# One shared ring of eight send slots, a new order of steps, and bulk loads begun at three places in a spectral convolution kernel

## Chip, cores and metric

The kernel runs on all 8 cores of one Trainium2 chip. Every core computes its own eighth of the tokens at the ends of the program and all channels of what can't be cut by tokens. The metric is the device time in microseconds of the slowest core.

## What is computed

One layer of a hybrid backbone on 2048 latent tokens and 128 context tokens, 1024 channels, all in f32. The part that matters here is the second of its two token mixers, two long convolutions done with FFTs:

```python
def fft_long_conv(u, k_f, bias):
    L = u.shape[1]
    U = jnp.fft.rfft(u, n=2 * L, axis=1)
    y = jnp.fft.irfft(U * k_f[None], n=2 * L, axis=1)[:, :L]
    return y + u * bias.astype(jnp.float32)
...
    k_f = hyena_filter_fft(x.shape[1], p['hf_w1'], p['hf_b1'], p['hf_w2'], p['hf_b2'], p['hf_w3'], p['hf_freq'])
    z = x1 * fft_long_conv(v, k_f[:, 0], p['hy_bias'][0])
    z = x2 * fft_long_conv(z, k_f[:, 1], p['hy_bias'][1])
```

Before it come the input projection and a gated linear recurrence (function `in_proj`), after it the output projection and a gated feed-forward (function `tail`).

## The kernel before

Function `hyena` works through the 512 channels of the convolutions in 4 tiles of 128 (`ct`), each with 2 convolutions (`order`): 8 turns, numbered 0 to 7. A turn convolves one tile with a filter spectrum, and beside it prepares the filter spectrum of the next turn. Each FFT of length 4096 is done as 64 by 64 in matrix products with tables, in two stages; between the stages the data must change sides (from one index on the partitions to the other), and that is done by an exchange through DRAM: ScalarE copies a block out of PSUM into a send slot, SyncE stores the slot to DRAM (`_send`) and loads it back in the other arrangement (`_fetch`), two steps later (`FETCH_LAG`).

All work is cut into steps, and their order is written out by hand in four strings, `START` (before turn 0), `FIRST` (turn 0), `BOTH` (turns 1 to 6) and `LAST` (turn 7). Every engine walks through the same strings in order and does its own share of each step, so a step's place in the string is its place in the queue of every engine that has to do with it. `moved` adds the `_send` and `_fetch` entries behind each first-stage step. The letters:

- the convolution: r `turn_rows` (4 steps, transposes, L1323), f `first` (8, first stage, L1331, two at a time on TensorE; copy into the send slot L1471), s `second` (8, second stage, L1342; ScalarE copies halves out, L1486 and L1487, GpSimd multiplies, L1539, VectorE multiplies and adds, L1572 and L1576), b `back1` (8, L1350, copy L1490), p `turn_pairs` (8, L1358, copy L1502), k `back2` (4, L1366; VectorE L1587, GpSimd L1555).
- the next turn's filter: t `taps` (8, L1376, VectorE L1599), g `f_first` (8, L1380, copy into the send slot L1477), h `f_second` (8, L1388; ScalarE L1495 and L1496, VectorE L1606 and L1607), H the same steps h4 to h7 when they are done one turn late.
- a and A: 4 parts per turn of a modulation product (L1440 with a load of its weights issued by ScalarE at L1524, L1444). C0 to C4: the context tokens' small convolution.
- bulk loads issued by ScalarE (function `loads`): L0 the first turn's, M0 stores a finished tile and loads gates, M1 loads the next v or the next filter inputs.

Slots: the convolution's exchange has 4 send slots (`sent`), the filter's another 4 (`f_sent`), each of 128 partitions by 512 f32, 256 KB. ScalarE's copy of step j waits until the send of step j - 4 out of the same slot has landed; SyncE's fetch of step j waits for send j. In the start, SyncE's fetch for g0 waits for stores of the stage before as well.

TensorE waits at s0 until all 8 fetches of the convolution's exchange have landed (`spectrum_loaded`) and at h0 until all 8 of the filter's have (`f_spectrum_loaded`). PSUM has 4 banks for the convolution's steps and 3 for the filter's, each taken in turn in the order of the strings. The taps have 2 buffers: VectorE's part of t_j waits for g_(j-2).

The first turn's bulk loads are issued in one step L0, which stands behind g7: the `back1` table, the gates of tile 0, and two parts of the modulation weights.

Of the kernel before, what the change touches and what calls it, by code (L numbers as in the profile page):

```python
# [13 lines left out]
P = 128  # L14
# [1056 lines left out]
def moved(stages, *names):  # L1071

    out = []
    for stage, j in stages:
        out.append((stage, j))
        if stage in names:
# [16 lines left out]
          "M1": "bulk_last", "L0": "load_tables"}  # L1093


def in_order(text):
# [26 lines left out]
def hyena(nc, sem, d, keep, finished):  # L1123


    with ExitStack() as ctx:
# [14 lines left out]
        sent = sb("hy_sent", [P, 4, 4, P])  # L1141
# [6 lines left out]
        f_sent = sb("f_sent", [P, 4, 4, P])  # L1148
# [14 lines left out]
        sent_done = [sem(f"hy_sent{i}_done") for i in range(4)]  # L1163
        f_sent_done = [sem(f"f_sent{i}_done") for i in range(4)]
# [29 lines left out]

        def sends_before(stage, j, turn, f_turn):

            return (f_turn if stage == "f_first" else turn) * 2 + j // 4

        with nc.Block() as block:
# [56 lines left out]
            def _(sp):  # L1256
                def batch(stage, j, ct, order, turn, f_turn):
                    if stage == "first_fetch":
                        sp.wait_ge(sent_done[j % 4], sends_before("first", j, turn, f_turn) * 16 + 16)
                        sp.dma_start(spectrum[SLOT_ROWS[j]:P:8], across(d["swap_first"][j])).then_inc(spectrum_loaded, 16)  # L1260
                    elif stage == "f_first_fetch":
# [7 lines left out]
                        sp.wait_ge(f_sent_done[j % 4], sends_before("f_first", j, turn, f_turn) * 16 + 16)  # L1269
# [1133 lines left out]
```

## Time and profile before

| | us |
|---|---|
| median of 3 runs | 1434.92 (1427.84 to 1435.7) |
| the profiled execution | 1433.35 |
| its span on the slowest core (core 2) | 1431.5 |
| the convolution stage within it, about | 534 to 1107 |

| engine on core 2 | busy us | share of the span |
|---|---|---|
| TensorE (PE) | 1257.0 | 88% |
| VectorE (DVE) | 896.9 | 63% |
| ScalarE (ACT) | 711.0 | 50% |
| GpSimd (POOL) | 406.5 | 28% |

A row of the trace's timeline reads: start, length, engine, line and operation, what it writes and reads, how many instructions are merged into it, and in brackets how long the engine had been idle before it and what ended that. An f32 matmul of 128 columns is recorded as two instructions, so a step of four matmuls has x8. Rows of a queue (SPq, ACTq) are DMA issues; their length is that of the issue, not of the transfer. In the trace the `back1` table is called back_table, and the tiles that share one place in memory are called early (tables, v, gates, swapped halves) or home (filter spectra).

### The profile page before, as it was taken

The page shows a single profiled execution, that of the slowest core. Times are in us where ns is not written, and L with a number is a line of the kernel's source. Part 1 is how long each engine was busy: PE and PEld are TensorE (multiplying, and loading weights), DVE is VectorE, ACT ScalarE, POOL GpSimd, SP SyncE. Part 2 cuts the span into 40 slices and gives each one's busy share as a digit, 9 for nine tenths or more (in the row PEclk, how much of TensorE's full clock was granted, in tenths as well). Part 3 has the DMA queues.
Part 4 walks back from the last instruction along what each step waited for, and adds up shares of the span by engine and source line. Part 5 has one row for each costly group of instructions (what it writes and reads, how often), then busy time and mean ns, then how long its engine had stood idle before and what let it go on. Part 6 is the DMA issues. An engine that isn't in the chain of part 4 may idle for free. (4 is left out here: it accounts for less than half of the span.)

```text
span 1431.5 us, 20926 instructions; the slowest of 8 cores (1410.1 to 1431.5 us)
## 1 busy us (share of the span) xinstructions
PE 1257.0 (88%) x7908; PEld 1064.2 (74%) x7908; DVE 896.9 (63%) x1451; ACT 711.0 (50%) x1266; POOL 406.5 (28%) x376
## 2 busy tenths in 40 slices
PE   5498999999999956699999998997978957999996
PEld 1276777777778654487878887886858847999996
DVE  5678468578569481445555655554443866999853
ACT  4563551551451722365757675664655435544541
POOL 4254322322323310021303213130313466223201
PEclk9589999999999988799999999999987989999999
DMA  8540011121111079655676848566542422444560
GB/s 265 174 147 30 31 55 67 38 65 49 52 61 40 6 178 278 188 170 188 187 218 195 256 148 245 192 191 202 162 153 89 155 73 74 148 148 136 163 202 32
DMA packets 125460, 195.17 MB, mean 136 GB/s; under 512 B 16622, under 2 KB 87662, under 8 KB 121710
## 3 DMA queue, kind: packets, MB, share of 16 engines
q1 hardware_dynamic: 116720, 158.63, 36.6%
q10 hardware_dynamic: 8640, 35.20, 7.6%
q8 instruction: 64, 1.05, 0.3%
q14 instruction: 36, 0.29, 0.1%
HBM read 146.63 MB, written 46.96 MB: 135 GB/s over the span
## 5 line engine op out<-in xcount | busy, mean ns | idle before, releaser
L1539 POOL TENSOR_TENSOR early<-early,home 128x512 f32<-128x512 f32 x64 | 86.6, 1357 | 329.8 <-ACT early L1487 329.6
L1805 PE MATMUL tail_banks<-tail_in_hi,tail_w_split 128*128 128x272 f32 (+1 forms) x656 | 148.8, 317 | 0.8 <-POOL tail_w_split L1973 0.8
L987 PE MATMUL in_banks<-xh_rest,in_w_hi 128*128 128x512 f32 (+2 forms) x384 | 137.9, 359 | 0.0
L987 PE MATMUL in_banks<-xl_rest,in_w_hi 128*128 128x512 f32 (+2 forms) x384 | 135.2, 352 | 0.0
L987 PE MATMUL in_banks<-xh_rest,in_w_lo 128*128 128x512 f32 (+2 forms) x384 | 135.2, 352 | 0.0
L446 ACT ACTIVATE padded<-in_banks 128x384 f32<-128x384 f32 (+1 forms) x80 | 33.7, 466 | 173.2 <-PE in_banks L987 76.0
L1805 PEld LDWEIGHTS tail_banks<-tail_in_hi,tail_w_split 128*128 128x128 f32 x656 | 112.6, 189 | 1.1 <-issue 1.0
L1599 DVE TENSOR_TENSOR hy_by_channel<-filter_bank,early 128x512 f32<-128x512 f32 x64 | 44.2, 691 | 108.8 <-PE filter_bank L1380 56.2
L1805 PE MATMUL tail_banks<-tail_in_lo,tail_w_split 128*128 128x272 f32 (+1 forms) x328 | 103.9, 317 | 0.0
L1342 PEld LDWEIGHTS conv_bank<-hy_spectrum,early 128*128 128x128 f32 x512 | 67.3, 205 | 34.2 <-issue 27.9
L2070 DVE SCALAR_TENSOR_TENSOR ffn_hidden<-grid,tail_early,ffn_hidden 128x256 f32<-128x256 f32 x176 | 87.3, 496 | 7.7 <-ACT grid L1935 2.2
L1342 PE MATMUL conv_bank<-hy_spectrum,early 128*128 128x128 f32 x512 | 72.4, 293 | 21.0 <-DMA hy_spectrum<-swap_first_dram 15.3
L1388 PE MATMUL filter_bank<-f_spectrum,early 128*128 128x128 f32 x512 | 70.5, 288 | 21.5 <-issue 18.2
L1477 ACT ACTIVATE f_sent<-filter_bank 128x512 f32<-128x512 f32 x64 | 38.2, 597 | 102.2 <-PE filter_bank L1380 62.1
L1606 DVE COPY home<-filter_bank 64x512 f32<-64x512 f32 x64 | 44.5, 695 | 68.7 <-ACT home L1499 43.9
L1388 PEld LDWEIGHTS filter_bank<-f_spectrum,early 128*128 128x128 f32 x512 | 63.8, 199 | 31.4 <-issue 29.0
L1376 PEld LDWEIGHTS filter_bank<-early 128*128 128x128 f32 x512 | 64.7, 199 | 30.0 <-issue 24.5
L1376 PE MATMUL filter_bank<-early 128*128 128x128 f32 x512 | 68.1, 285 | 15.3 <-PEq L333 14.5
L987 PEld LDWEIGHTS in_banks<-xl_rest,in_w_hi 128*128 128x128 f32 x384 | 72.3, 188 | 8.7
L987 PEld LDWEIGHTS in_banks<-xh_rest,in_w_lo 128*128 128x128 f32 x384 | 72.2, 188 | 8.8
L987 PEld LDWEIGHTS in_banks<-xh_rest,in_w_hi 128*128 128x128 f32 x384 | 72.2, 188 | 8.7
L987 PE MATMUL in_banks<-xh_first,in_w_hi 128*128 128x512 f32 x160 | 70.8, 442 | 8.8 <-POOL in_w_lo L140 5.1
(251 smaller groups left out, 3245.2 us busy)
## 6 DMA issues: line engine op xcount, KB each, us to landing
swap_f_first_dram<-f_sent SPq DMA_DIRECT2D x64, 256.0 KB, 6.1
f_spectrum<-swap_f_first_dram SPq DMA_DIRECT2D x64, 256.0 KB, 6.0
swap_first_dram<-hy_sent SPq DMA_DIRECT2D x64, 256.0 KB, 3.9
hy_spectrum<-swap_first_dram SPq DMA_DIRECT2D x64, 256.0 KB, 4.7
tail_early<-w_up_in SPq DMA_DIRECT2D x29, 512.0 KB, 4.0
in_w_whole<-w_in_in SPq DMA_DIRECT2D x20, 512.0 KB, 4.1
home<-x_rows_in SPq DMA_DIRECT2D x17, 512.0 KB, 8.2
pre_dram<-in_result SPq DMA_DIRECT2D x8, 1088.0 KB, 5.5
```

The lines of the kernel that those rows point to most:

```text
L446: last = nc.scalar.activation(padded[:, to:to + width], bank[:, first:first + width], ACT.Copy)
L987: last = pe.matmul(by_tile(out, b), weight[:, u, k], in_block(first, rest, b, k), start=(k == 0 and j == 0), stop=(k == KM - 1 and j == 2))
L1342: last = pe.matmul(four(bank)[:, q], second_t[:, g], spectrum[:, g], start=True, stop=True)
L1376: last = pe.matmul(four(bank)[:, q], hidden[:, rt * P:rt * P + P], w3[:, f_order(order, turn)], start=True, stop=True)
L1388: last = pe.matmul(four(bank)[:, q], second_t[:, 4 * j + q], f_spectrum[:, 4 * j + q], start=True, stop=True)
L1477: nc.scalar.activation(f_sent[:, j % 4].rearrange("p q c -> p (q c)"), filtered, ACT.Copy).then_inc(out[stage], 1)
L1539: nc.gpsimd.tensor_tensor(swapped[:, j % 2], swapped[:, j % 2], f_im[:, 4 * j:4 * j + 4], ALU.mult).then_inc(cross_ready, 1)
L1599: nc.vector.tensor_tensor(flat4(taps[:, j % 2]), filtered, flat4(decay[:, 4 * j:4 * j + 4]), ALU.mult).then_inc(out[stage], 1)
L1606: nc.vector.tensor_copy(to[64:128], filtered[64:128])
L1805: last = pe.matmul(out, weight[:, slot, i], value(k), start=(first and i == 0 and j == 0), stop=(final and i == tiles - 1 and j == 2))
L2070: last = nc.vector.scalar_tensor_tensor(out=lat, in0=grid[:, f % 2, dy:dy + OWN_LAT // GRID_W, dx:dx + GRID_W], scalar=tap_weight(f, dy, d ...
```

## The change

`sent` gets eight slots and `f_sent` goes; both exchanges use slot j for step j. The convolution's copy f_j now waits for the filter's send j that is one turn old (`f_sent_done[j]`), the filter's copy g_j for the convolution's send j (`sent_done[j]`); each slot has a semaphore of its own. The four strings are written anew. L0 is split in three: L2 (modulation weights) stands behind r1 and ahead of g7, L1 (gates) behind f0, L0 (the `back1` table) behind h0.

```diff
-START = in_order("t0 t1 g0 C1 t2 r0 t3 g1 g2 g3 t4 g4 t5 g5 t6 g6 r1 t7 g7 L0 f0 C4 f1 f2 f3 r2 h0 f4 f5 h1 r3 f6 h2 "
-                 "h3 f7 h4 h5 h6 h7")
-FIRST = in_order("C0 t0 g0 t1 C1 M0 g1 C2 t2 t3 t4 g2 g3 t5 a0 g4 t6 s0 A0 s1 g5 t7 s2 b0 s3 a1 s4 b1 A1 s5 g6 b2 s6 "
-                 "g7 s7 b3 a2 b4 b5 b6 b7 A2 a3 p0 p1 p2 p3 A3 p4 h0 M1 p5 k0 h1 k1 h2 p6 p7 C3 k2 h3 C4 k3")
-BOTH = in_order("r0 r1 f0 f1 f2 f3 t0 r2 H4 f4 t1 f5 H5 r3 H6 C0 f6 H7 f7 g0 C1 t2 t3 g1 t4 g2 C2 g3 t5 t6 M0 t7 g4 "
-                 "s0 a0 g5 s1 A0 s2 g6 b0 g7 s3 s4 a1 b1 s5 b2 A1 s6 s7 b3 b4 b5 a2 b6 A2 b7 a3 p0 p1 p2 A3 p3 p4 C3 "
-                 "p5 k0 h0 h1 k1 p6 M1 p7 C4 k2 h2 h3 k3")
-LAST = in_order("r0 r1 f0 f1 f2 f3 H4 r2 f4 f5 H5 r3 f6 f7 H6 H7 C0 C2 a0 A0 a1 M0 s0 s1 A1 s2 b0 s3 a2 s4 b1 s5 b2 "
-                 "A2 s6 s7 b3 b4 a3 b5 b6 A3 b7 p0 p1 p2 C3 p3 p4 p5 k0 k1 p6 p7 k2 k3")
+START = in_order("t0 t1 t2 g0 r0 t3 g1 g2 t4 g3 g4 t5 t6 g5 C1 t7 g6 r1 L2 g7 f0 L1 f1 f2 C4 f3 r2 h0 L0 f4 f5 h1 r3 "
+                 "f6 h2 h3 f7 h4 h5 h6 h7")
+FIRST = in_order("C0 t0 g0 t1 C1 g1 C2 t2 t3 t4 M0 g2 g3 t5 a0 g4 A0 s0 t6 g5 s1 s2 s3 b0 t7 a1 s4 g6 b1 A1 s5 b2 s6 "
+                 "g7 b3 s7 b4 b5 a2 A2 b6 b7 a3 M1 p0 p1 p2 p3 A3 k0 h0 p4 p5 k1 h1 p6 p7 C3 h2 h3 k2 C4 k3")
+BOTH = in_order("r0 r1 f0 f1 f2 f3 t0 r2 C0 H4 t1 f4 f5 r3 H5 H6 f6 H7 f7 g0 C1 g1 t2 t3 C2 t4 g2 g3 M0 t5 g4 t6 a0 "
+                 "s0 s1 A0 g5 t7 s2 s3 g6 b0 s4 a1 b1 s5 b2 s6 g7 b3 A1 s7 b4 b5 a2 b6 A2 b7 a3 p0 A3 p1 p2 p3 k0 p4 "
+                 "C3 p5 h0 h1 k1 p6 M1 p7 h2 k2 C4 h3 k3")
+LAST = in_order("r0 r1 f0 C0 f1 f2 f3 H4 r2 f4 f5 H5 r3 f6 f7 H6 H7 C2 a0 A0 a1 M0 s0 s1 A1 s2 s3 b0 a2 s4 b1 s5 b2 "
+                 "A2 s6 b3 s7 b4 a3 b5 b6 b7 A3 p0 p1 p2 p3 k0 p4 p5 k1 p6 p7 k2 C3 k3")
...
-        sent = sb("hy_sent", [P, 4, 4, P])
+        sent = sb("hy_sent", [P, 8, 4, P])
...
-        f_sent = sb("f_sent", [P, 4, 4, P])
...
-        sent_done = [sem(f"hy_sent{i}_done") for i in range(4)]
-        f_sent_done = [sem(f"f_sent{i}_done") for i in range(4)]
+        sent_done = [sem(f"hy_sent{i}_done") for i in range(8)]
+        f_sent_done = [sem(f"f_sent{i}_done") for i in range(8)]
...
                 if stage == "load_tables":
                     engine.dma_start(back1_t[:], d["back1_table"]).then_inc(back1_loaded, 16)
+                elif stage == "load_first_gates":
                     load_gates(engine, 0, 0)
+                elif stage == "load_first_late":
                     for c in range(2):
                         engine.dma_start(wada[c][:], d["w_ada_late"][c]).then_inc(ada_loaded[c], 16)
...
-                        sp.wait_ge(sent_done[j % 4], sends_before("first", j, turn, f_turn) * 16 + 16)
+                        sp.wait_ge(sent_done[j], turn * 16 + 16)
...
-                        sp.wait_ge(f_sent_done[j % 4], sends_before("f_first", j, turn, f_turn) * 16 + 16)
+                        sp.wait_ge(f_sent_done[j], f_turn * 16 + 16)
...
                     elif stage == "first":
                         act.wait_ge(mm[stage], turn * 8 + j + 1)
-                        if sends_before(stage, j, turn, f_turn):
-
-                            act.wait_ge(sent_done[j % 4], sends_before(stage, j, turn, f_turn) * 16)
-                        nc.scalar.activation(sent[:, j % 4].rearrange("p q c -> p (q c)"), bank,
+                        act.wait_ge(f_sent_done[j], turn * 16 + 16)
+                        nc.scalar.activation(sent[:, j].rearrange("p q c -> p (q c)"), bank,
                                              ACT.Copy).then_inc(out[stage], 1)
                     elif stage == "f_first":
                         act.wait_ge(mm[stage], f_turn * 8 + j + 1)
-                        if sends_before(stage, j, turn, f_turn):
-                            act.wait_ge(f_sent_done[j % 4], sends_before(stage, j, turn, f_turn) * 16)
-                        nc.scalar.activation(f_sent[:, j % 4].rearrange("p q c -> p (q c)"), filtered,
+                        if f_turn:
+                            act.wait_ge(sent_done[j], f_turn * 16)
+                        nc.scalar.activation(sent[:, j].rearrange("p q c -> p (q c)"), filtered,
                                              ACT.Copy).then_inc(out[stage], 1)
```

## Rows read from the trace of the kernel before

**Rows 1.** The page, busy time of TensorE: us, share of the span, instructions.
```profile
PE 1257.0 (88%) x7908; PEld 1064.2 (74%) x7908; DVE 896.9 (63%) x1451; ACT 711.0 (50%) x1266; POOL 406.5 (28%) x376
```
**Rows 2.** List of the cores: span and mean granted clock; slowest and fastest.
```profile
core 2: 1431.5 us, clock 0.936
...
core 7: 1410.1 us, clock 0.946
```
**Rows 3.** Stretches of core 2: start, turns 3 and 6; columns in the first line.
```profile
core 2: us, PE busy (x) PEld busy (x) DVE busy (x) ACT busy (x) POOL busy (x), PEclk, DMA share, GB/s
...
564.00:582.20 18.20, 0.01 (x1) 0.04 (x1) 0.00 (x0) 2.27 (x6) 0.00 (x0) 0.61 0.98 295
...
783.90:844.90 61.00, 59.53 (x495) 50.92 (x495) 34.83 (x63) 41.34 (x80) 13.12 (x12) 1.00 0.68 201
...
971.90:1043.20 71.30, 62.49 (x495) 52.69 (x495) 35.41 (x61) 41.42 (x80) 14.76 (x12) 0.93 0.58 167
```
**Rows 4.** Timeline of TensorE, core 2, the first h0.
```profile
582.19 2.05 PE L1388 MATMUL filter_bank<-f_spectrum,early 128*128 128x128 f32 x8 [18.22 <-issue]
```
**Rows 5.** Timeline of ScalarE, core 2, the start: g4's copy, first and last bulk load.
```profile
549.88 1.24 ACT L1477 ACTIVATE f_sent<-filter_bank 128x512 f32<-128x512 f32 x2 [5.25 <-DMA swap_f_first_dram<-f_sent]
...
559.70 0.39 ACTq L1238 DMA_DIRECT2D early<-back_table_in  x1
...
561.09 1.20 ACTq L1241 DMA_DIRECT2D wada_late<-w_ada_late_in  x1
```
**Rows 6.** DMAs issued from 515 to 600 us: KB each, us to landing.
```profile
early<-back_table_in ACTq DMA_DIRECT2D x1, 2048.0 KB, 10.7
...
early<-pre_dram ACTq DMA_DIRECT2D x1, 1088.0 KB, 15.2
early<-w_ada_late_in ACTq DMA_DIRECT2D x1, 512.0 KB, 17.4
```
**Rows 7.** Timeline of SyncE's queue, core 2, the start: filter sends and fetches.
```profile
549.88 0.58 SPq L1270 DMA_DIRECT2D f_spectrum<-swap_f_first_dram  x1
...
555.79 0.32 SPq L1279 DMA_DIRECT2D swap_f_first_dram<-f_sent  x1
...
560.32 0.32 SPq L1279 DMA_DIRECT2D swap_f_first_dram<-f_sent  x1
560.68 12.48 SPq L1270 DMA_DIRECT2D f_spectrum<-swap_f_first_dram  x3
```
**Rows 8.** The page, DMA issues of the filter's exchange: KB each, median us to landing.
```profile
swap_f_first_dram<-f_sent SPq DMA_DIRECT2D x64, 256.0 KB, 6.1
f_spectrum<-swap_f_first_dram SPq DMA_DIRECT2D x64, 256.0 KB, 6.0
```
**Rows 9.** Timeline of TensorE, core 2, turn 0: h0.
```profile
639.06 1.42 PE L1388 MATMUL filter_bank<-f_spectrum,early 128*128 128x128 f32 x8 [1.89 <-DMA f_spectrum<-swap_f_first_dram]
```
**Rows 10.** Timelines of TensorE and SyncE: s0, g7, s6, h0, last fetches (turn 1); s0 (turn 6).
```profile
680.24 1.13 PE L1342 MATMUL conv_bank<-hy_spectrum,early 128*128 128x128 f32 x8 [1.15 <-DMA hy_spectrum<-swap_first_dram]
...
686.59 1.02 PE L1380 MATMUL filter_bank<-hy_by_channel,early 128*128 128x512 f32 x2
...
694.61 2.05 PE L1342 MATMUL conv_bank<-hy_spectrum,early 128*128 128x128 f32 x16 [1.64 <-DVE hy_spectrum L1572]
...
708.43 2.03 PE L1388 MATMUL filter_bank<-f_spectrum,early 128*128 128x128 f32 x16
...
692.18 6.05 SPq L1270 DMA_DIRECT2D f_spectrum<-swap_f_first_dram  x3
...
1002.75 2.05 PE L1342 MATMUL conv_bank<-hy_spectrum,early 128*128 128x128 f32 x8 [7.41 <-DMA hy_spectrum<-swap_first_dram]
```
**Rows 11.** Core 0, turn 4, timelines of ScalarE (g7's copy) and TensorE (b2).
```profile
869.80 0.60 ACT L1477 ACTIVATE f_sent<-filter_bank 128x512 f32<-128x512 f32 x1 [5.46 <-DMA swap_f_first_dram<-f_sent]
...
872.39 1.16 PE L1350 MATMUL conv_bank<-early,hy_spectrum 128*128 128x128 f32 x8 [3.89 <-DVE hy_spectrum L1572]
```
**Rows 12.** Steps on tile hy_spectrum, core 2, whole span: idle of TensorE before them (us, times).
```profile
  DMA hy_spectrum<-swap_first_dram: 15.3, 6
  DVE hy_spectrum L1572: 5.7, 6
```

More of the change, by code:

```diff
@@ L1092 @@
 OTHERS = {"C0": "ctx_turn", "C1": "ctx_taps", "C2": "ctx_forward", "C3": "ctx_back", "C4": "ctx_filter", "M0": "bulk_middle",
-          "M1": "bulk_last", "L0": "load_tables"}
+          "M1": "bulk_last", "L0": "load_tables", "L1": "load_first_gates", "L2": "load_first_late"}
 def in_order(text):
     return moved([(OTHERS[q], 0) if q in OTHERS else (STEPS[q[0]], int(q[1:])) for q in text.split()], "first", "f_first")
-START = in_order("t0 t1 g0 C1 t2 r0 t3 g1 g2 g3 t4 g4 t5 g5 t6 g6 r1 t7 g7 L0 f0 C4 f1 f2 f3 r2 h0 f4 f5 h1 r3 f6 h2 "
-                 "h3 f7 h4 h5 h6 h7")
-FIRST = in_order("C0 t0 g0 t1 C1 M0 g1 C2 t2 t3 t4 g2 g3 t5 a0 g4 t6 s0 A0 s1 g5 t7 s2 b0 s3 a1 s4 b1 A1 s5 g6 b2 s6 "
-                 "g7 s7 b3 a2 b4 b5 b6 b7 A2 a3 p0 p1 p2 p3 A3 p4 h0 M1 p5 k0 h1 k1 h2 p6 p7 C3 k2 h3 C4 k3")
-BOTH = in_order("r0 r1 f0 f1 f2 f3 t0 r2 H4 f4 t1 f5 H5 r3 H6 C0 f6 H7 f7 g0 C1 t2 t3 g1 t4 g2 C2 g3 t5 t6 M0 t7 g4 "
-                 "s0 a0 g5 s1 A0 s2 g6 b0 g7 s3 s4 a1 b1 s5 b2 A1 s6 s7 b3 b4 b5 a2 b6 A2 b7 a3 p0 p1 p2 A3 p3 p4 C3 "
-                 "p5 k0 h0 h1 k1 p6 M1 p7 C4 k2 h2 h3 k3")
-LAST = in_order("r0 r1 f0 f1 f2 f3 H4 r2 f4 f5 H5 r3 f6 f7 H6 H7 C0 C2 a0 A0 a1 M0 s0 s1 A1 s2 b0 s3 a2 s4 b1 s5 b2 "
-                 "A2 s6 s7 b3 b4 a3 b5 b6 A3 b7 p0 p1 p2 C3 p3 p4 p5 k0 k1 p6 p7 k2 k3")
+START = in_order("t0 t1 t2 g0 r0 t3 g1 g2 t4 g3 g4 t5 t6 g5 C1 t7 g6 r1 L2 g7 f0 L1 f1 f2 C4 f3 r2 h0 L0 f4 f5 h1 r3 "
[7 more added lines that the diff above has]
+                 "A2 s6 b3 s7 b4 a3 b5 b6 b7 A3 p0 p1 p2 p3 k0 p4 p5 k1 p6 p7 k2 C3 k3")
 CONV_CHAIN = [q for q in BOTH if q[0] in ("turn_rows", "first", "second", "back1", "turn_pairs", "back2")]
@@ L1182, in each_turn @@
             for stage, j in START:
-                of_conv = stage in ("load_tables", "turn_rows") or stage.startswith("first")
+                of_conv = stage.startswith("load_") or stage == "turn_rows" or stage.startswith("first")
                 batch(stage, j, 0, 0, *((0, 1) if of_conv else (None, 0)))
@@ L1193, in hyena @@
                   filter_order.append((stage, j, f_turn)) if stage in ("taps", "f_first", "f_second") else None)
-        def sends_before(stage, j, turn, f_turn):
-            return (f_turn if stage == "f_first" else turn) * 2 + j // 4
         with nc.Block() as block:
@@ L1275, in batch @@
                         sp.wait_ge(out["first"], turn * 8 + j + 1)
-                        sp.dma_start(d["swap_first"][j], sent[:, j % 4]).then_inc(sent_done[j % 4], 16)
+                        sp.dma_start(d["swap_first"][j], sent[:, j]).then_inc(sent_done[j], 16)
                     elif stage == "f_first_send":
                         sp.wait_ge(out["f_first"], f_turn * 8 + j + 1)
-                        sp.dma_start(d["swap_f_first"][j], f_sent[:, j % 4]).then_inc(f_sent_done[j % 4], 16)
+                        sp.dma_start(d["swap_f_first"][j], sent[:, j]).then_inc(f_sent_done[j], 16)
                 sp.dma_start(ctx_fwd[:], d["ctx_forward_table"]).then_inc(ctx_fwd_loaded, 16)
@@ L1456, in batch @@
                     filtered = filter_bank[:, filter_order.index((stage, j, f_turn)) % 3] if (stage, j, f_turn) in filter_order else None
-                    if stage in ("load_tables", "bulk_middle", "bulk_last"):
+                    if stage.startswith("load_") or stage.startswith("bulk_"):
                         loads(act, stage, ct, order, turn)
```

## Prediction

> **What bounds the kernel now.** I read the totals of the page first [rows 1]: TensorE is busy 88% of the span, so time is to be had only where it stands still. The list of cores [rows 2] says that the slowest core sets the metric, by 21 us over the fastest; all eight run the same program on the same amount of work. Cutting the convolution stage into its turns (numbered 0 to 7) [rows 3] shows what a turn is made of: turn 3 has 59.5 us of matmul in 61.0 us, so its floor is TensorE's work; turn 6 has 62.5 in 71.3, and in the start, ahead of turn 0, there are 18.2 us with nothing. The tail that follows isn't touched and can't begin before the last turn's z, so what the stage gains the kernel gains. TensorE's own list then names the stops: 18.22 us for the first filter's spectrum [rows 4], 1.89 us for the next one's [rows 9], and inside the turns two kinds, waits for the convolution's exchange before the first `second` step s0 (1.15 in turn 1, 7.41 in turn 6) and waits for VectorE between the `second` steps (1.64 in turn 1) [rows 10]. Over the whole stage these two kinds come to 15.3 and 5.7 us, each in 6 places [rows 12].
>
> **Part 1, the start.** ScalarE reached the bulk loads at 559.70, right after the last copy g7, and issued all four by 561.1 [rows 5]: 2048 KB of back1 table, 1088 KB of gates, twice 512 KB of w_ada [rows 6]. SyncE had issued the last filter send at 560.32; the last fetch could follow only when that had landed, at the end of the row of three fetches (560.68 + 12.48 = 573.2) [rows 7], and TensorE went on at 582.19. So send and fetch of the last slot took 21.9 us, where the page's medians for the same transfers are 6.1 and 6.0 [rows 8], 12.1 together: 9.8 us are the price of 4160 KB of bulk beside them. The change leaves back1 (49% of the bytes) until after h0, so half of the excess goes: 21.9 - 4.9 = 17.0. w_ada is now issued ahead of g7 and some of it is through by then, I take another 0.5: 16.5 us. Second, g7 itself: g4's copy waited 5.25 us for a slot [rows 5], which the ring of eight takes away, and the new order gives TensorE more steps between a taps step and the first-stage matmul that needs it. But the send can't move as far: SyncE stood before the first fetch until 549.88 (it waits there for stores of the stage before) and needs about 1.5 us for each following pair of send and fetch; g6's send was at 555.79 [rows 7], so g7's can be at 557.5, 2.8 us earlier. 557.5 + 16.5 = 574.0 against 582.2: **-8 us**. Bounds: with a chain at the median 12.1 it is 569.6, -12.6; with an unchanged 21.9 it is -2.8; and 0 if w_ada, now issued between the sends, slows those by as much as they could gain. What covers the moved pieces: back1 is first read by b0, which the order puts behind all eight h steps and the first half of turn 0's, and it took 10.7 us to land [rows 6]; it now runs beside the first convolution exchange, whose last part was awaited by nobody in turn 0 (TensorE shows no idle time before its s0). If that cover goes, the price is the landing of back1 at most, 10.7 us. The issue of two DMAs ahead of g7 holds ScalarE up by at most the 1.2 us of rows like 561.09 and is covered by SyncE's own pace.
>
> **A rule against this.** The row shows the last send at twice its median while bulk is queued on the other queue [rows 7, 8]. The Trainium skill, DMA: Bandwidth & Descriptors, section on queues, rings and completion order, says that each DMA engine goes round between the queues that have work, a packet at a time. By that, half the bulk is not half the damage for as long as any is queued: the chain would keep its 21.9 us if gates and w_ada lasted as long as it does, and the start would give only 2.8 us (rival A below).
>
> **Part 2, turn 0.** TensorE waits 1.89 us before h0 for the filter exchange [rows 9]. The change puts k0 ahead of h0, which covers it, but issues M1 (the next decay table, 2.2 MB by its shape) before p0, when the last fetch is under way. I take **-1 us**, between -1.9 (wait gone) and +3 (the fetch slowed as in the start, a third of the 9.8 us).
>
> **Part 3, the ring in the turns.** ScalarE waits for a filter send at g4 and g7 of the turns, as it does in the start [rows 5, 11]. Most of that is not TensorE's time: in front of g4 TensorE waits for the exchange anyway. They cost where a copy of the `second` steps is queued behind g7 on ScalarE. Core 0 shows it bare: g7's copy waits 5.46 us, and TensorE then stands 3.89 us in front of a `back1` step [rows 11]. On core 2 the like is 1.64 us in turn 1 [rows 10] and 5.7 in all [rows 12]. With eight slots g_j waits for the convolution's send j of the same turn's beginning, and f_j for the filter's send j of the turn before; every one of them has been fetched again, or is about to be, when the copy comes, so I price both waits at nothing (if g0 or g1 met its send still under way, it would be the 6.1 us median at most [rows 8]). The new order also spreads g5, t7, g6, g7 and A1 between the `second` steps, so that more work of TensorE covers each round ScalarE, GpSimd, VectorE. Of core 2's 5.7 us I take **-4**, between 0 and -5.7 (more on cores like 0, which isn't the slowest).
>
> **Part 4, what the order takes.** Between f7 and s0, t7 (one step of eight matmuls) goes out and a0 (sixteen small ones) comes in: less cover for the convolution's exchange, at most one step of about 1 us, I take a third of that in the four turns that wait: **+1**, bounds 0 and +6. g7 moves from behind b0 to behind s6. From s0 to g7 were 6.35 us for six full steps and two small ones, so a step is about 0.9 us; t7, s3, s4, b1, s5, b2, s6 are seven more, g7 is 6 us later. h0 stays 28.2 us after s0. Before, g7 began at 686.59, the last fetch was issued at 692.18 + 6.05 = 698.2 less its own 0.5, and with the median 6.0 landed by 703.7: 17.1 us from g7 [rows 8, 10]. Now 708.43 - 692.6 = 15.8 us are left. Without g7's wait (1.4 us there, 5.46 on core 0) it is just enough, and late sends meet less traffic; I take **+2** over six turns, bounds 0 and +18. The rest of the new order (C0 and r3 earlier, g1 ahead of t2, all of it between f3 and s0 and with the same steps in sum) leaves the times of f7 and s0 where they are: 0. Turn 7: C0 earlier ends a wait that lies ahead of another for the same exchange, and k0 and C3 change places within work that TensorE does without a stop: 0, between -1 and +1 (C3 is now just ahead of the last k3, and its length is the price if C3 waits).
>
> **Sum.** -8 - 1 - 4 + 1 + 2 = -10 us. The profiled execution took 1433.35 us (span 1431.5 and 1.85 around it): 1423.35. It lies 1.6 us under the median 1434.92 and 5.5 over the lowest run, so the turn-6 stop of 7.41 us is probably of the usual kind of bad luck of some core, and I leave it in. **1423 us.**
>
> **Rivals.** (A) The bulk is only moved: w_ada slows sends 3 to 6, gates the last, and the start gives 2.8 us or nothing; for it speaks that the DMA queues are loaded before 559.7 too (share of 0.98 in the row of 564 to 582, but not idle before), against it that the page's median of a send is 6.1 us and only the one beside the bulk took twice that. With parts 2 to 4 at -2: 1433.35 - 2.8 - 2 = 1428.6, up to 1431.4. Chance 0.19. (B) The filter exchange, now ending 6 us later, is late for h0 in each middle turn. It decides where g7 to landing exceeds 15.8 us; before it was 17.1 by medians with ring waits in it. At 3 us over in each of six turns: +18 instead of +2, 1439; a stop also costs matmuls at the low clock after it, as turn 6 shows (62.5 us of matmul against 59.5, granted clock 0.93) [rows 3]. Chance 0.11. (C) Everything is better: start at its bound -12.6, ring at -5.7, no new waits: 1433.35 - 12.6 - 1.9 - 5.7 = 1413.2. Chance 0.12. (D) The change does what it says, but the slowest core is slow by its exchange stops (1.15, 7.41 [rows 10]), which it doesn't touch, and a longer one eats the gain: 1432. Chance 0.05. The forecast, 1415 to 1428, has 0.53.
>
> **How the numbers follow.** A measurement of this kernel tells 0.5%, about 7 us, from no change: faster is below 1427.7. The forecast and C are faster (0.65 less a little at the edge, 0.64), A and D and that edge the same (0.24), B slower (0.12 with rounding). The range reaches from C nearly to B: 1410 to 1436.
>
> **What would show it.** Right: the first filter step h0 begins at 572 to 576 us instead of 582.2; no waits of ScalarE for filter sends; stops between `second` steps under 1 us each; turns 1 to 5 at 60 to 64 us. Wrong: that step still after 579 (A); a wait of filter_bank for f_spectrum at each h0 (B); back1 late at b0, or the first convolution exchange late at s0 of turn 0.

## The result, and the profile after

The changed kernel takes 1422.7 us (median of 20 runs) against 1434.8 for the kernel before (20 runs): ratio 0.991, 95% interval 0.989 to 0.993. The forecast was 1423. Ratios here and below, and the last two columns of the table further down, leave out the executions in which a die ran at a lower clock or that were over 1.5% above the fastest of their kernel, while medians include them; the profiled execution of after, 1433.3 us (span 1431.5), is one of those left out, by its length, with no die at a lower clock. Its slowest core, core 0, is read below for what made it long, and core 2 for comparison with the rows of before; what is said of its stops is held against the other kernels' profiles.

The list of cores of the kernel after:
```profile
core 0: 1431.5 us, clock 0.932
core 1: 1401.2 us, clock 0.945
core 2: 1410.8 us, clock 0.938
...
core 6: 1397.2 us, clock 0.945
```
The mean of the eight spans fell from 1419.5 to 1408.4 us; the slowest is 20.7 us over core 2, which was the slowest before [rows 2]. So the cores gained 11 us in the mean and the slowest of them nothing. Where, the timeline of TensorE shows on core 0, first h0 (L1385), h0 of turn 0, then s0 (L1339) of turns 2 and 6:
```profile
577.46 2.04 PE L1385 MATMUL filter_bank<-f_spectrum,early 128*128 128x128 f32 x8 [21.67 <-issue]
...
634.79 2.05 PE L1385 MATMUL filter_bank<-f_spectrum,early 128*128 128x128 f32 x8 [1.55 <-DMA f_spectrum<-swap_f_first_dram]
...
746.08 3.75 PE L1339 MATMUL conv_bank<-hy_spectrum,early 128*128 128x128 f32 x16 [10.51 <-DMA hy_spectrum<-swap_first_dram]
...
1003.41 1.83 PE L1339 MATMUL conv_bank<-hy_spectrum,early 128*128 128x128 f32 x7 [7.31 <-DMA hy_spectrum<-swap_first_dram]
```
and on core 2, the row that answers to [rows 4]; its h0 is 6.0 us earlier, though the stop is still 17.14 of the 18.22:
```profile
576.23 0.98 PE L1385 MATMUL filter_bank<-f_spectrum,early 128*128 128x128 f32 x3 [17.14 <-issue]
```
SyncE's queue on core 2 (first fetch, and sends 3 to 7 with the fetches between, answering to [rows 7]):
```profile
551.52 0.58 SPq L1267 DMA_DIRECT2D f_spectrum<-swap_f_first_dram  x1
...
555.73 0.65 SPq L1276 DMA_DIRECT2D swap_f_first_dram<-hy_sent  x1
558.52 0.54 SPq L1267 DMA_DIRECT2D f_spectrum<-swap_f_first_dram  x1
559.11 2.33 SPq L1276 DMA_DIRECT2D swap_f_first_dram<-hy_sent  x1
561.48 2.00 SPq L1267 DMA_DIRECT2D f_spectrum<-swap_f_first_dram  x1
563.53 2.26 SPq L1276 DMA_DIRECT2D swap_f_first_dram<-hy_sent  x1
569.64 3.60 SPq L1267 DMA_DIRECT2D f_spectrum<-swap_f_first_dram  x3
```
The last send leaves at 563.5, not at 557.5 as forecast and later than the 560.3 of before. g7's copy isn't the reason: it ended at 556.3. SyncE stands in its fetches, each of which waits for a send, and in its issues themselves: from 559.11 to 563.5 a send took 2.33 us to issue and a fetch 2.00, where [rows 7] has 0.32 and 0.58. On core 0 the issue of one send took 8.84 us:
```profile
556.11 8.84 SPq L1276 DMA_DIRECT2D swap_f_first_dram<-hy_sent  x1
```
No run here shows what an issue waits for; the long ones lie beside the bulk. The DMAs that core 0 issued from 549.8 to 553.8 us show how long the sends and fetches beside the bulk took (KB each, median us to landing):
```profile
early<-pre_dram ACTq DMA_DIRECT2D x1, 1088.0 KB, 15.8
f_spectrum<-swap_f_first_dram SPq DMA_DIRECT2D x4, 256.0 KB, 13.2
swap_f_first_dram<-hy_sent SPq DMA_DIRECT2D x3, 256.0 KB, 16.5
early<-w_ada_late_in ACTq DMA_DIRECT2D x1, 512.0 KB, 12.1
```
and those that it issued from 568.1 to 574.0, when gates and w_ada were in:
```profile
f_spectrum<-swap_f_first_dram SPq DMA_DIRECT2D x4, 256.0 KB, 4.0
swap_f_first_dram<-hy_sent SPq DMA_DIRECT2D x1, 256.0 KB, 5.3
```
The delay was moved from the last send and fetch (21.9 us before, 12.7 now on core 2) to the sends before them. Stretches of core 2, turns 3 and 6, and of core 0, turns 2 and 6 (columns as in [rows 3]):
```profile
769.80:831.50 61.70, 59.71 (x496) 50.84 (x496) 34.75 (x62) 41.37 (x80) 12.66 (x12) 1.00 0.70 207
955.60:1017.40 61.80, 59.73 (x495) 50.85 (x495) 36.12 (x60) 41.37 (x79) 14.47 (x12) 1.00 0.70 192
```
```profile
712.30:785.00 72.70, 61.47 (x496) 52.79 (x496) 35.02 (x60) 41.45 (x80) 14.70 (x12) 0.93 0.64 190
972.50:1043.30 70.80, 62.42 (x495) 53.18 (x495) 35.12 (x60) 41.38 (x80) 14.71 (x12) 0.93 0.58 168
```
Turn 6 of core 0 is turn 6 of core 2 before [rows 3]: one stop of 7.3 us at s0, a granted clock of 0.93, 3 us more of matmul. Idle of TensorE by what ended it, steps on hy_spectrum, core 2 and then core 0 (answering to [rows 12]):
```profile
  DMA hy_spectrum<-swap_first_dram: 4.9, 5
  DVE hy_spectrum L1567: 3.8, 6
```
```profile
  DMA hy_spectrum<-swap_first_dram: 23.1, 4
  DVE hy_spectrum L1567: 1.9, 3
```

What the long stops are. Core 0, DMAs issued from 732.0 to 733.2, just ahead of the stop that ends at 746.08:
```profile
early<-pre_dram ACTq DMA_DIRECT2D x1, 1088.0 KB, 12.8
hy_spectrum<-swap_first_dram SPq DMA_DIRECT2D x1, 256.0 KB, 13.9
swap_f_first_dram<-hy_sent SPq DMA_DIRECT2D x1, 256.0 KB, 15.2
```
The last fetch of the convolution's exchange (issued 732.05) and M0's gates (732.96) land at the same time, 745.9 and 745.8. The kernel before has the same pair in its 7.41 us stop, DMAs of core 2 issued from 992.7 to 993.2:
```profile
early<-pre_dram ACTq DMA_DIRECT2D x1, 1088.0 KB, 9.6
hy_spectrum<-swap_first_dram SPq DMA_DIRECT2D x1, 256.0 KB, 9.5
```
So it wasn't a core's chance lateness alone: in the even turns M0 loads the next gates, beside the last convolution fetch. How much this costs depends on how closely the two meet. Over turns 2, 4 and 6 of all cores of the 14 kernels profiled here (336 fetches), the last fetch took 8.4 to 11.6 us in the 14 cases in which the gates were issued ahead of it or less than 0.5 us behind it, 5.4 in the mean at 1 to 1.5 us behind, and 4.2 at 2 to 3 us.

Why the smaller transfer takes as long as the larger one can be seen in the packets. Core 0 from 737 to 741 us, q10 being the queue of the gates and q1 that of the exchange (packets, MB, share of 16 engines):
```profile
q10 hardware_dynamic: 173, 1.08, 73.5%
q1 hardware_dynamic: 164, 0.27, 25.2%
```
Core 2, in the start, from 557 to 561:
```profile
q10 hardware_dynamic: 176, 0.67, 86.9%
q1 hardware_dynamic: 184, 0.22, 15.9%
```
Where both queues have work they move about as many packets each, but the bulk's are three to four times as large. And the end of the stop isn't bandwidth at all: from 743.5 to 745.5 the DMA share of core 0 was 0.07, about one engine of 16, on which packets of the two queues still alternate; both transfers landed when it was done.
```profile
743.50:745.50 2.00, 0.00 (x0) 0.00 (x0) 0.00 (x0) 0.00 (x0) 0.00 (x0) 0.50 0.07 27
```

### The profile page after: what moved, and what is told of

Its sections match the earlier page's. It is cut to its first block and busy times, and to the rows that moved or that the text cites. A ratio compares the mean times of both kernels' runs of the same rounds, so it can differ in the third digit from the quotient of the medians.

```text
span 1431.5 us, 20921 instructions; the slowest of 8 cores (1397.2 to 1431.5 us)
## 1 busy us (share of the span) xinstructions
PE 1257.9 (88%) x7908; PEld 1066.0 (74%) x7908; DVE 894.3 (62%) x1451; ACT 710.7 (50%) x1266; POOL 404.7 (28%) x376
## 5 line engine op out<-in xcount | busy, mean ns | idle before, releaser
L1339 PE MATMUL conv_bank<-hy_spectrum,early 128*128 128x128 f32 x512 | 73.8, 297 | 25.1 <-DMA hy_spectrum<-swap_first_dram 23.1
L1385 PE MATMUL filter_bank<-f_spectrum,early 128*128 128x128 f32 x512 | 68.4, 285 | 24.6 <-issue 21.7
L1339 PEld LDWEIGHTS conv_bank<-hy_spectrum,early 128*128 128x128 f32 x512 | 67.1, 208 | 28.5 <-issue 25.6
L1385 PEld LDWEIGHTS filter_bank<-f_spectrum,early 128*128 128x128 f32 x512 | 63.7, 200 | 29.9 <-issue 27.5
L1373 PE MATMUL filter_bank<-early 128*128 128x128 f32 x512 | 69.9, 285 | 14.4 <-PEq L333 13.2
L1571 DVE TENSOR_TENSOR hy_spectrum<-hy_spectrum,early 128x512 f32<-128x512 f32 x64 | 54.4, 850 | 35.2 <-POOL early L1534 34.5
```

What stands on the lines that cost most here:

```text
L1339: last = pe.matmul(four(bank)[:, q], second_t[:, g], spectrum[:, g], start=True, stop=True)
L1373: last = pe.matmul(four(bank)[:, q], hidden[:, rt * P:rt * P + P], w3[:, f_order(order, turn)], start=True, stop=True)
L1385: last = pe.matmul(four(bank)[:, q], second_t[:, 4 * j + q], f_spectrum[:, 4 * j + q], start=True, stop=True)
L1571: nc.vector.tensor_tensor(spectrum[:, 4 * j:4 * j + 4], spectrum[:, 4 * j:4 * j + 4], swapped[:, j % 2], ALU.add).then_inc(slots_ready, 1)
```

## The experiments

Each kernel's ratio is to the kernel before on the same chip, whose median was 1430.7 us for the first four, 1429.8 for the next four, 1434.9 for three, 1432.2 for the last. The next columns are means over the eight cores of one profiled execution, in us: start of the first h0; idle of TensorE directly ahead of s0, summed over the eight turns; the same ahead of h0 behind the first; all its other idle of over 0.25 us from each s0 to the next h0 (to the last step in turn 7); and the span. The last two are from all the executions that the ratios are of: the mean span of the eight cores, and how far the slowest lies over that mean (for the kernel before, the 61 executions that were taken beside the kernels below).

| kernel | median | ratio, 95% interval | first h0 | s0 | h0 | others | span | all cores | slowest |
|---|---|---|---|---|---|---|---|---|---|
| before | 1434.8 | 1 | 580.4 | 4.4 | 1.5 | 12.2 | 1419.5 | 1419.9 | +9.1 |
| after | 1422.7 | 0.991 (0.989 to 0.993) | 575.6 | 7.9 | 1.5 | 5.8 | 1408.4 | 1403.2 | +15.6 |
| b_ring | 1421.2 | 0.992 (0.990 to 0.995) | 581.6 | 2.7 | 1.2 | 6.6 | 1407.2 | 1407.9 | +10.9 |
| b_split | 1426.1 | 0.997 (0.995 to 0.999) | 574.2 | 3.0 | 1.5 | 15.0 | 1416.6 | 1414.6 | +9.4 |
| a_bulk_once | 1429.0 | 0.998 (0.995 to 1.000) | 578.4 | 8.7 | 2.0 | 6.0 | 1409.8 | 1409.5 | +16.8 |
| a_two_rings | 1421.1 | 0.993 (0.990 to 0.996) | 574.7 | 4.5 | 0.5 | 8.2 | 1401.9 | 1404.3 | +15.3 |
| a_old_turns | 1416.5 | 0.993 (0.990 to 0.996) | 574.0 | 2.5 | 1.3 | 7.1 | 1401.7 | 1401.9 | +14.1 |
| a_gates_late | 1414.9 | 0.990 (0.988 to 0.992) | 571.7 | 2.4 | 6.5 | 4.4 | 1402.0 | 1400.8 | +10.6 |
| a_g7_early | 1416.0 | 0.992 (0.990 to 0.995) | 574.4 | 6.5 | 2.3 | 2.7 | 1402.5 | 1401.2 | +14.2 |
| a_gates0_late | 1430.1 | 0.999 (0.996 to 1.001) | 568.3 | 7.8 | 9.7 | 7.2 | 1410.9 | 1409.8 | +14.5 |
| c_gates0_mid | 1418.7 | 0.991 (0.987 to 0.995) | 570.2 | 8.3 | 1.0 | 6.0 | 1402.3 | 1400.2 | +16.9 |
| c_gates_late_g7_early | 1410.8 | 0.985 (0.982 to 0.989) | 574.4 | 3.1 | 3.4 | 2.6 | 1400.5 | 1399.4 | +9.6 |
| c_start_free | 1410.5 | 0.985 (0.982 to 0.989) | 564.1 | 4.7 | 0.8 | 6.4 | 1390.8 | 1395.1 | +13.8 |
| c_best_free | 1410.7 | 0.986 (0.983 to 0.989) | 563.5 | 3.8 | 4.9 | 3.1 | 1394.7 | 1394.5 | +15.4 |

The last two columns say something that the ratios hide. The change took 16.7 us off the mean core, but the distance of the slowest core from it grew from 9.1 to 15.6 us, which took back 6.5. (The profiled execution of after, with a mean of 1408.4, is 5.2 us over the kernel's 1403.2, so its stops are more than is usual for it.) Every kernel here with the new START has 13.8 us or more of it, apart from two of the three with M0 behind s0, a_gates_late and c_gates_late_g7_early; with the old START it is 9.1 to 10.9. Why isn't settled.

Each core's semaphores in this stage are its own, and so is the DRAM that the exchange goes through; where an expectation below speaks of a core's partners, no such thing is in the code, and what it means is only how that core's stops happened to fall.

**b_ring**: the kernel before with one ring of eight and nothing else.
```diff
-sp.dma_start(d["swap_f_first"][j], f_sent[:, j % 4])
+sp.dma_start(d["swap_f_first"][j], sent[:, j])
```


> The kernel before with the ring of eight slots alone: old order, bulk loads at one place. Theory (ring): the waits of ScalarE for filter sends at g4 and g7 go, and with them the stops of TensorE between the second steps (5.7 us on core 2, up to 11 us on core 0): 1428 to 1431. The start stays as it was (h0 at 576 to 584 us), since SyncE and the bulk set it. Rival (order): the waits are hidden anyway and the time stays at 1435.


Measured 0.992, nearly the whole gain of the change and more than was expected (0.995 at best). The waits of ScalarE for a filter send, 26.4 us per core before, are gone, and the "others" fall from 12.2 to 6.6. TensorE's idle ahead of steps on hy_spectrum was, on core 0 of the kernel before and then of b_ring:
```profile
  DVE hy_spectrum L1572: 13.3, 9
  DVE hy_spectrum L1576: 0.8, 1
```
```profile
  DVE hy_spectrum L1569: 3.8, 6
  DVE hy_spectrum L1573: 0.6, 1
```
Core 2, from which the term of 4 us was sized, had 5.7 [rows 12] and 7.7 in all its "others", for a mean of 12.2.

**b_split**: the kernel before with the bulk at three places only.
```diff
-g6 r1 t7 g7 L0 f0 C4 f1 f2 f3 r2 h0 f4
+g6 r1 L2 t7 g7 f0 L1 C4 f1 f2 f3 r2 h0 L0 f4
```


> The kernel before with the bulk loads begun at three places alone (modulation weights behind r1, gates behind f0, back1 table behind h0). Theory (bulk): 2 MB less beside the first filter's exchange lets h0 begin some 5 us earlier, as in the changed kernel (571 to 579 us): 1430. Rival (only moved): the weights slow the sends 3 to 6 by what the table no longer does, h0 stays at 576 to 584 and the time at 1435.


0.997. h0 comes 6.2 us earlier, but 2.9 us of that arrive at the end of the mean span: the stage from h0 to its last step is 2.7 us longer than before (513.7 for 511.0), with 15.0 of "others" for 12.2.

**a_bulk_once**: the changed kernel with all bulk behind g7 again.
```diff
-r1 L2 g7 f0 L1 f1 f2 C4 f3 r2 h0 L0 f4
+r1 g7 L0 L1 L2 f0 f1 f2 C4 f3 r2 h0 f4
```


> The changed kernel with all first bulk loads at one place again, right behind g7. Theory (bulk): h0 goes back by 5 us or more (4 MB are queued beside the last sends): 1428. Rival (only moved): g7 is out at 552 us here, so the send of g7 goes before the bulk starts to hurt, h0 stays at 571 to 579 and the time at 1423.


0.998 to 0.991: the split is worth some 0.7% in the changed kernel. h0 came 2.8 us later, where 5 or more were expected, yet the mean core of all executions took 6.3 us longer (1409.5 for 1403.2) with the slowest as far from it as in after (16.8 for 15.6). So the loss isn't one of how the stops fall on the slowest core; where the rest of the 6.3 us lies, the two profiles don't show.

**a_two_rings**: the new order and bulk places with two rings of four.
```diff
-sent = sb("hy_sent", [P, 8, 4, P])
+sent = sb("hy_sent", [P, 4, 4, P])
+f_sent = sb("f_sent", [P, 4, 4, P])
```


> The changed kernel's order and bulk places with two rings of four slots as before. Theory (ring): g4's and g7's copies wait for sends again and stops between the second steps come back: 1427 to 1430. Rival (order): g7 stands 6 us later, the send before it in its slot has landed by then, and only g4's wait is left, which lies under the wait for the convolution's exchange: 1423.


0.993, the same as after within the intervals: ScalarE again waits 27.9 us for sends, but the "others" are only 8.2. With the second steps spread as in the new order most of those waits lie beside TensorE's work. Ring and order of the turns remove largely the same stops: with neither, b_split has 15.0 us of them.

**a_old_turns**: ring, new START and bulk places, with FIRST, BOTH and LAST as before the change.


> The changed kernel (ring of eight, new START, bulk at three places), but with the turns (FIRST, BOTH, LAST) ordered as before the change. Theory 1: ring and order of the turns both remove the same stops between the second steps, and the order's other effect is longer waits ahead of s0 (mean over cores 7.9 us with it, 2.7 with the ring in the old order). So the ring's 0.992 and the split's 0.997 multiply: ratio 0.989, about 1416 us; s0 waits 3 to 4 us in the mean, h0 of the first filter at 575. Theory 2: the order of the turns brings a gain of its own beside the ring: then without it the time is 1426 or more. Theory 3: the slowest core's luck sets the end whatever the order: 1422, as the changed kernel.


0.993: no difference from after that these intervals can tell, and 0.989, the first theory's, lies just outside them. The profile moves as the first theory says, though: s0 waits 2.5 for 7.9. Beside the ring the new order of the turns brings nothing measurable.

**a_gates_late**: M0 behind s0 in the middle turns.
```diff
-C2 t4 g2 g3 M0 t5 g4 t6 a0 s0 s1 A0
+C2 t4 g2 g3 t5 g4 t6 a0 s0 M0 s1 A0
```


> The changed kernel, but M0 (in the even turns the next gates, in the odd ones the next convolution's rows) is issued behind s0 in the middle turns, not ahead of t5 beside the last fetches of the convolution's exchange. Theory 1: that bulk is what lengthens the waits ahead of s0: they fall from a mean of 7.9 us to 3, and the time to 1418. Theory 2: the waits come from fewer TensorE steps between f7 and s0 and from which core's partner is late; the mean stays at 6 to 9 us and the time at 1421 to 1423. If the load is then late for its reader, a wait of VectorE for gates shows and the time is above 1425.


The waits ahead of s0 of turns 2, 4 and 6 are 0.0 in the mean (1.7, 1.2 and 1.2 in after; over all turns 2.4 for 7.9). They came back one exchange later, at h0 of the same turns, 2.6, 2.3 and 1.6. TensorE on core 6, h0 of turn 4:
```profile
882.27 3.65 PE L1385 MATMUL filter_bank<-f_spectrum,early 128*128 128x128 f32 x16 [4.80 <-DMA f_spectrum<-swap_f_first_dram]
```
The gates are issued 7.3 us behind the last fetch here (2.05 in after, in the mean), and no last fetch of turns 2, 4 and 6 took over 5.4 us. The cause of the s0 stops in even turns is shown; the cure needs slack in the filter's exchange.

**a_g7_early**: g7 behind b0 in the middle turns.
```diff
-s2 s3 g6 b0 s4 a1 b1 s5 b2 s6 g7 b3 A1
+s2 s3 g6 b0 g7 s4 a1 b1 s5 b2 s6 b3 A1
```


> The changed kernel, but with g7 behind b0 in the middle turns as before the change, so that the last filter part leaves 5 to 6 us earlier. Theory 1: with the ring, nothing of the gain needs g7 late, and h0 has just enough cover either way: waits ahead of h0 fall from a mean of 1.5 us to about 0.5, time 1421 to 1423 (same). Theory 2 (rival B at work on some core): those waits were hidden in the slowest core's time and the kernel becomes faster by 3 us or more, 1419 or less. Theory 3: g7's late place is what keeps the stops between the second steps short; they rise from 5.8 us to 9 and more, time 1426.


0.992, as after. h0 waits didn't fall (2.3 for 1.5), so the late g7 costs nothing at h0 (rival B is out), and theory 3 is reversed: the "others" fell to 2.7.

**a_gates0_late**: the first gates (1088 KB) from behind f0 to behind g7 of turn 0.


> The changed kernel, but the first gates (1088 KB), issued behind f0 ahead of the first h0, are issued behind g7 of turn 0. Theory 1: an exchange transfer in flight with bulk lasts until the bulk is through, whatever its own size, so with a quarter of the bulk gone the last filter part comes as much earlier as those bytes take, 3 to 4 us: the first h0 at 572, time 1419. Theory 2: w_ada, which is issued ahead of g7, sets the pace of sends 3 to 7 by itself: h0 stays at 575 and the time at 1422. In both the gates must be in before turn 0's first reader, else VectorE waits for them and 3 us or more are lost.


0.999. The first h0 came 7.3 us earlier, to 568.3, more than the expected 4; all was lost in turn 0, 75.1 us from s0 to s0 for 64.0. Core 6, h0 of turn 0, and the DMAs it issued from 615 to 624 us:
```profile
641.10 2.04 PE L1385 MATMUL filter_bank<-f_spectrum,early 128*128 128x128 f32 x8 [10.04 <-DMA f_spectrum<-swap_f_first_dram]
```
```profile
early<-decay_in ACTq DMA_DIRECT2D x1, 2176.0 KB, 16.7
early<-pre_dram ACTq DMA_DIRECT2D x1, 1088.0 KB, 8.3
f_spectrum<-swap_f_first_dram SPq DMA_DIRECT2D x2, 256.0 KB, 11.0
```
The gates held the last send, and so pushed the last fetch (issued 624.40) behind M1's decay table (623.36), with which it landed.

**c_gates0_mid**: the same gates right behind s0 of turn 0.
```diff
-s0 t6 g5 s1
+s0 L1 t6 g5 s1
```


> The changed kernel, but the first gates (1088 KB) are issued right behind s0 of turn 0, in the place where their first version sat ahead of the first h0, and where the run with them behind g7 made the filter exchange of turn 0 late by 8.6 us. Theory 1 (a transfer of the exchange lasts until the bulk beside it is through; the bulk costs only where an exchange with no slack is under way): the first h0 is at 568 to 570, as in the run with the gates behind g7, the wait ahead of turn 0's next h0 falls from 8.6 to under 2 us, turn 0 is back at 64 us, and the time is 1423 less 6, 1417. Theory 2: the start's 7 us are given back later whatever is done (the later stops are set by the partners' pace, not by the bulk): time 1422. Theory 3: the gates still meet the filter exchange: a wait of 3 us or more ahead of h0 of turn 0.


0.991: first h0 at 570.2, h0 waits back at 1.0, turn 0 at 63.9 us and the mean span 6.1 us under after's, as theory 1 says; the slowest core of that execution had 20.3 us of s0 waits. By the intervals the time isn't to be told from that of after. Over all executions the mean core gained 3.0 us on after and the slowest lies 16.9 us over it: half the start's 5.4 us stays in the mean, and the spread between the cores hides it in the metric.

**c_gates_late_g7_early**: a_gates_late and a_g7_early together.
```diff
-M0 t5 g4 t6 a0 s0 s1 A0 g5 t7 s2 s3 g6 b0 s4 a1 b1 s5 b2 s6 g7 b3 A1
+t5 g4 t6 a0 s0 M0 s1 A0 g5 t7 s2 s3 g6 b0 g7 s4 a1 b1 s5 b2 s6 b3 A1
```


> The changed kernel with M0 behind s0 and g7 behind b0 in the middle turns (M0 alone: waits ahead of s0 of turns 2, 4 and 6 gone, 1.4 us each, but 2.2 us each ahead of h0 of the same turns; g7 alone: the time 1416). Theory 1: the gates take their bandwidth from whichever exchange is under way; behind s0 that is the filter's, and g7 5 us earlier gives it the slack: both waits under 0.7 us, turns 62 us, time 1411. Theory 2: g7 earlier puts its send right into the gates' transfer and the wait ahead of h0 stays at 2 us or more: time 1415.


0.985, 1410.8 us, all six runs within 1408.5 to 1413.2: the first of three that beat the changed kernel, their intervals lying just below its own. s0 of turns 2, 4 and 6 waits 0.2, 0.3 and 0.2, h0 of turns 4 and 6 0.4 and 0.8; h0 of turn 2 still 2.2. Most of the gain is in the slowest core's distance from the mean, 9.6 us for 15.6.

**c_start_free**: no bulk before the first h0.
```diff
-r1 L2 g7 f0 L1 f1 f2 C4 f3 r2 h0 L0 f4
+r1 g7 f0 f1 f2 C4 f3 r2 h0 L2 L0 f4
```
(and L1 behind s0 of turn 0, as above)


> The changed kernel with no bulk at all before the first h0: w_ada and then the back1 table behind h0, the gates behind s0 of turn 0. Theory 1: the last filter part then takes what the medians of the page say, 12 us from send to spectrum, sends at their 1.5 us pace: last send 557 or earlier, the stop before the first h0 10 to 13 us, the first h0 at 565; then 3 MB lie beside the first convolution exchange, whose slack of 3 to 5 us is used up, a wait ahead of s0 of turn 0 of 3 us or more; time 1419. Theory 2: the last send is bound by the pace of the taps and copies and not by the bulk: h0 stays at 568 and only the waits come: 1422 or more.


0.985, 1410.5 us, more than theory 1 gave. Core 0, first h0, and its DMAs issued from 546 to 556 us:
```profile
560.85 2.05 PE L1385 MATMUL filter_bank<-f_spectrum,early 128*128 128x128 f32 x8 [7.26 <-issue]
```
```profile
f_spectrum<-swap_f_first_dram SPq DMA_DIRECT2D x7, 256.0 KB, 4.4
swap_f_first_dram<-hy_sent SPq DMA_DIRECT2D x5, 256.0 KB, 4.7
```
A send took 4.7 us where it took 16.5 beside gates and w_ada. The 3 MB behind h0 cost nothing that shows: s0 of turn 0 waits 0.1.

**c_best_free**: both sets of moves.


> The changed kernel with both sets of moves: no bulk ahead of the first h0, the first gates behind s0 of turn 0, and in the middle turns M0 behind s0 and g7 behind b0. Theory 1 (two collisions at two places, each with its own price): the two ratios multiply, 0.9851 times 0.9851 over the changed kernel's own 0.991 gives 0.979, about 1404 us; stop before the first h0 9 us, waits ahead of s0 about 3 us in the mean and those between the second steps under 3. Theory 2: the slowest core's time is set by its partners' lateness, which neither set removes: no better than either alone, 1410.


0.986: no better than either alone, as theory 2 has it, though not by its reason: the mean core, 1394.5 us, is no better than c_start_free's 1395.1, and the slowest lies 15.4 us over it, not 9.6 as with the moves in the turns alone. The slowest core is core 1, with 14.4 us of h0 waits. Its longest, and the DMAs issued from 617 to 619 us:
```profile
632.27 2.05 PE L1385 MATMUL filter_bank<-f_spectrum,early 128*128 128x128 f32 x8 [8.98 <-DMA f_spectrum<-swap_f_first_dram]
```
```profile
early<-decay_in ACTq DMA_DIRECT2D x1, 2176.0 KB, 14.2
f_spectrum<-swap_f_first_dram SPq DMA_DIRECT2D x1, 256.0 KB, 14.4
early<-mlp_w_in ACTq DMA_DIRECT2D x1, 128.0 KB, 14.3
```
The same collision at a third place, M1 of turn 0. Whether moving M1 would free the rest is open.

## Why the prediction was right, and where it wasn't

**The total** was right (1423 for 1422.7), and that it came so close is luck. The mean core gained 16.7 us where 10 were forecast, and the slowest core's distance from the mean, for which the sum has no term, took 6.5 of them back.

**Part 1, the start (-8).** h0 came 6.0 us earlier on core 2 and 4.8 in the mean: 576.2 on core 2, just over the 572 to 576 that was to show it right. The step that failed is "g7's [send] can be at 557.5": it left at 563.5 on core 2 and 564.9 in the mean (558.0 before). The bulk that now starts earlier holds back sends 3 to 6, and SyncE can issue no later send before the fetch that waits for them; its own issues beside the bulk are long too. What made up for it is the second half, send and fetch, put at 16.5 us: 12.7 on core 2, where the weights had landed by then and the gates landed at 568.8. Sharing the excess out by bytes (49% for back1) is also wrong in kind. Taking away the 1088 KB of gates gave 5.4 us (after to c_gates0_mid), w_ada's 1024 KB another 6.1 (to c_start_free), and back1's 2048 KB 2.8 (a_bulk_once to after) or 6.2 (before to b_split), in both with w_ada and gates started earlier.

**The rule and rival A.** The last fetch took 13.9 us beside 12.8 us of gates and landed with them, and the queues moved 173 and 164 packets in the same 4 us. The Trainium skill, DMA: Bandwidth & Descriptors, section on queues, rings and completion order, says that each DMA engine goes round between the queues with work, a packet at a time. The trace agrees; that the exchange loses by it follows from its smaller packets, 0.27 MB for 1.08, though no run changed their size. The consequence drawn in the prediction, that half the bulk isn't half the damage, held for the sends; rival A's price of 2.8 us didn't, because the gates landed before the last send and fetch were through.

**Part 2, turn 0 (-1).** Right: h0 of turn 0 waited 1.5 us before and 0.3 after, in the mean.

**Part 3, ring and second steps (-4).** Right in mechanism, mis-sized: the "others" fell by 6.4 us in the mean, and the ring alone takes the stage behind h0 from 511.0 to 497.4 us in the profiled executions. I sized it by the slowest core, which had 7.7 us of such stops where the mean was 12.2, and could lose few. The slowest core of one execution isn't the slowest of the next: a cost that all cores bear is to be read from all of them. "Stops under 1 us each, no waits for filter sends" showed as said.

**Part 4, what the order takes (+1, +2).** h0 of turns 1 to 6: from 0.0 to 1.3 us in the mean, for my +2. s0: the waits rose from 4.4 to 7.9 us, and the price of +1 named the wrong reason. In turns 1 to 6 TensorE reached s0 4.6 us after the last fetch was issued, for 4.8 before, so the cover fell by some 0.1 us. The rise of 3.5 us is 1.6 in turn 7, 1.1 in turns 2, 4 and 6 and 0.8 in turns 1, 3 and 5; for the first two the sum has nothing.

The first is the zero for turn 7, put between -1 and +1: the wait there rose from 1.0 to 2.6 us. It is 1.8 to 3.1 us in all ten kernels with the new LAST and 0.3 to 1.0 in the four with the old one. TensorE reaches this s0 2.7 us after the last fetch is issued, for 3.6 before. What left the stretch between f7 and s0 is C0; that it alone is the reason wasn't tested.

The second is turns 2, 4 and 6, from 3.0 to 4.1 us, under "the rest of the new order (...) leaves the times of f7 and s0 where they are: 0". M0 was moved ahead by two taps steps and nothing priced it. That its gates make these waits is shown, since with M0 behind s0 they were gone; that its move made them longer isn't. The gates were issued 2.05 us behind the last fetch in the mean, for 2.25 before, and what differs is how often the two met within 1 us: 4 times of 24 in after, 3 to 5 in a_bulk_once and a_g7_early, 1 in a_two_rings (with 1.8 us of waits) and 2 before. Such counts may be chance.

**The sum.** Behind this stands a reading that failed, the 7.41 us stop as "the usual kind of bad luck of some core": the timeline of ScalarE's queue around that row has the gates at 992.75, beside the last fetch.

**Rivals.** A's mechanism was at work, not its price; B didn't come (a_g7_early); D's mechanism was at work too: it made the profiled execution of after (its slowest core is 1431.5 by exchange stops), and in the median it took part of the gain and not all.

**What a stop costs.** Over the 112 core traces of the 14 kernels, a least-squares fit of the span on the table's columns gives 0.99 us for each us of the first h0, 1.3 for one of s0 wait, 1.3 for one of h0 wait and 1.4 for one of the others, each known to about 0.1; what is left scatters by 3.6 us. A surplus over 1 is what a lower granted clock after a stop would give, as in core 0's turns 2 and 6 at 0.93 above; that it is the reason for the whole surplus isn't shown.

## What to carry to other kernels

Bulk on another queue costs a short chained exchange not its share of the bytes but up to the whole landing time of the bulk, the more so the smaller the packets of the exchange are beside those of the bulk. So put it where no transfer is under way whose end is awaited: here behind the first h0 and s0 of turn 0 (c_start_free, 1.5% in all for 0.9%), and look at each place for the next exchange that it meets. When an order is rewritten, price every DMA that changes its place, also those that nobody meant to move. Read a cost that all cores bear from all cores, and take no stop of the slowest for luck before the DMAs issued around it have been read.

## What the runs showed of the hardware

Transfers of very different size issued together landed together: 256 KB and 1088 KB in 13.9 and 12.8 us, and 256, 128 and 2176 KB in 14.4, 14.3 and 14.2 us, where 256 KB alone took 4 to 5. Two queues with work moved about as many packets each, 173 and 164 in 4 us, and so bytes in the proportion of their packets, 1.08 and 0.27 MB. The last microseconds of such a pair can be one DMA engine of 16 (a share of 0.07 for 2 us). The issue of a DMA by SyncE, mostly 0.3 to 0.7 us otherwise, took up to 8.84 us while bulk was queued on the other queue.
